# Cross attention's output projection in two halves of channels, the first among the caches of heads 2 and 3

## What was changed

The matrix is packed in two halves of 1024 input channels (heads 0 and 1, heads 2 and 3), four blocks each, a block now holding 512 output channels. The first half is multiplied and added to `X` between the key and value blocks of heads 2 and 3; the second follows behind the last value block. Each bank sums 8 products instead of 16, and `X` is added to 96 times instead of 48. The transposes and the scores of head 3 change places, as do two steps of ScalarE.

```diff
@@ order of the blocks
         plan_v(1, 0, 1, 2, 3)
-        plan_k(3, 0, 1, 2, 3)
-        plan_v(2, 0, 1, 2, 3)
+        plan_h(("co", 0, 0), w_co_d[0])
+        plan_k(3, 0, 1)
+        plan_h(("co", 0, 1), w_co_d[1])
+        plan_k(3, 2, 3)
+        plan_v(2, 0, 1)
+        plan_h(("co", 0, 2), w_co_d[2])
+        plan_v(2, 2, 3)
+        plan_h(("co", 0, 3), w_co_d[3])
         plan_v(3, 0, 1, 2, 3)
-        for j in range(8):
-            plan_h(("co", j), w_co_d[j])
+        for j in range(4):
+            plan_h(("co", 1, j), w_co_d[4 + j])
@@ TensorE
+            def co_block(part, jb):
+
+                slot, hi = h_in(("co", part, jb))
+                w = slot[:, :, :].rearrange("p (c a) n -> p c (a n)", a=2)
+                for j in range(4):
+                    m = jb * 4 + j
+                    for ti, (t0, n) in enumerate(TM):
+                        b = take(("co", part, m, ti), DVE, "co", part, m, ti)
+                        if m == 0:
+                            for hf in range(2):
+                                e.wait_ge(DVE.sem, DVE.at("pv", part * 2 + 1, hf, 2))
+                                e.wait_ge(ACT.sem, ACT.at("pv", part * 2 + 1, hf, 3))
+                            if ti == 2:
+                                e.wait_ge(ACT.sem, ACT.at("ot", part * 2 + 1))
+                        for c in range(8):
+                            t = e.matmul(PS[:, b, 0:n], w[:, c, j * 128:(j + 1) * 128], qc[:, part * 8 + c, t0:t0 + n], start=c == 0, stop=c == 7)
+                        t.then_inc(PE.sem, PE.up("co", part, m, ti))
+                PE.note("h", hi)
@@
             prompt_scores(3)
-            sample_scores(3, 0, 1, 2, 3)
             sample_out(1)
-            sample_values(2, 0, 1, 2, 3)
+            co_block(0, 0)
+            sample_scores(3, 0, 1)
             prompt_transposes(3)
+            co_block(0, 1)
+            sample_scores(3, 2, 3)
+            sample_values(2, 0, 1)
+            co_block(0, 2)
             sample_probs(3)
+            sample_values(2, 2, 3)
             prompt_values(3)
+            co_block(0, 3)
             sample_out(2)
             sample_values(3, 0, 1, 2, 3)
             sample_out(3)
-            for jb in range(8):
...
+            for jb in range(4):
+                co_block(1, jb)
@@ ScalarE
             sample_sums(1)
+            prompt_turned(3)
             sample_exps(3)
-            prompt_turned(3)
@@ VectorE
+            def co_block(part, jb):
+                for m in range(jb * 4, jb * 4 + 4):
+                    for ti, (t0, n) in enumerate(TM):
+                        e.wait_ge(PE.sem, PE.at("co", part, m, ti))
+                        e.tensor_tensor(X[:, m, t0:t0 + n], X[:, m, t0:t0 + n], PS[:, pacc.bank(("co", part, m, ti)), 0:n], ALU.add).then_inc(DVE.sem, DVE.up("co", part, m, ti))
+                    if part == 1:
+                        DVE.note("X", "ffn", m)
+                        if m > 0:
+                            add_squares("ffn", m - 1)
@@
             prompt_softmax(3)
+            co_block(0, 0)
+            prompt_softmax_end(3)
+            co_block(0, 1)
             sample_softmax(3)
-            prompt_softmax_end(3)
+            co_block(0, 2)
             sample_probs(3)
             prompt_out(3)
-            for m in range(16):
...
+            co_block(0, 3)
+            for jb in range(4):
+                co_block(1, jb)
             add_squares("ffn", 15)
@@ host
+def halves(w):
+
+    return np.ascontiguousarray(w.reshape(2, 8, 128, 4, 512).transpose(0, 3, 2, 1, 4)).reshape(8, 128, 16, 256)
...
-        w_co=pack(f(inp["w_co"][0]), 256), ...
+        w_co=halves(f(inp["w_co"][0])), ...
```

More of the change, by code:

```diff
@@ L2416 @@
         w_out=pack(f(inp["w_out"][0]), 256), w_cq=pack(f(inp["w_cq"][0]), 256), w_mk=pack(f(inp["w_mk"][0]), 256), w_mv=pack(f(inp["w_mv"][0]), 256),
-        w_co=pack(f(inp["w_co"][0]), 256), w_up=pack(f(inp["w_up"][0]), 256), w_down=pack(f(inp["w_down"][0]), 256),
+        w_co=halves(f(inp["w_co"][0])), w_up=pack(f(inp["w_up"][0]), 256), w_down=pack(f(inp["w_down"][0]), 256),
     )
```

## What the kernel has to compute

```python
def cross_attn(h, mk, mv, w):
    B, T, _ = h.shape
    q = (h @ w['w_cq']).reshape(B, T, X_HEADS, X_HD)
    s = jnp.einsum('bthd,bnhd->bhtn', q, mk.astype(q.dtype)).astype(jnp.float32) * (X_HD ** -0.5)
    p = jax.nn.softmax(s, axis=-1)
    o = jnp.einsum('bhtn,bnhd->bthd', p.astype(h.dtype), mv.astype(h.dtype)).reshape(B, T, D_MODEL)
    return o @ w['w_co']

# in block():
    x = x + cross_attn(rmsnorm(x, w['g_xattn']), mk, mv, w).astype(x.dtype)
    hf = rmsnorm(x, w['g_ffn'])
    x = x + (jnp.square(jax.nn.relu(hf @ w['w_up'])) @ w['w_down']).astype(x.dtype)
```

## Where the time went without the edit

| what | value |
|---|---|
| time, median of 3 runs | 2472.3 us (2468.15 to 2473.7) |
| the profiled execution: time, span of its slowest core | 2470.5 us, 2469.0 us |
| spans of the 8 cores | 2437.2 to 2469.0 us |
| busy: TensorE, VectorE, ScalarE, GpSimd | 85%, 39%, 26%, 4% |
| chain that ended last | TensorE 70%, DMA 11%, VectorE 9% |
| output projection (L1013) on that chain | 5% |
| mean granted TensorE clock | 0.931 |

### Profiler output for the unedited kernel

One profiled execution on the slowest core, in us unless ns is written; L12 is line 12 of the kernel. 1 busy time (PEld: TensorE's weight loads), 2 busy tenths in 40 slices (PEclk: granted clock), 3 DMA queues, 4 the chain that ended last, 5 costly groups with the idle time before them and its releaser, 6 DMA issues.

```text
span 2469.0 us, 37197 instructions; the slowest of 8 cores (2437.2 to 2469.0 us)
## 1 busy us (share of the span) xinstructions
PE 2092.8 (85%) x14360; PEld 1387.6 (56%) x14360; DVE 956.6 (39%) x1711; ACT 652.7 (26%) x1090; POOL 108.3 (4%) x198
## 2 busy tenths in 40 slices
PE   1877987797878753999886799999999999999993
PEld 0555655564646543666543366666666666666661
DVE  4735554425343432673321133333233333322235
ACT  3445534355343521331111132200120021002110
POOL 1000000000000000000000000000000000000000
PEclk9988988899989886999987899999999999999996
DMA  9465666454322287544789944667666666664425
GB/s 227 84 138 138 138 147 112 89 88 78 69 44 52 43 207 154 119 77 93 131 147 168 162 78 96 134 123 145 127 138 130 129 144 129 124 141 86 77 44 138
DMA packets 70957, 289.29 MB, mean 117 GB/s; under 512 B 13166, under 2 KB 26606, under 8 KB 47362
## 3 DMA queue, kind: packets, MB, share of 16 engines
q0 software_dynamic: 33440, 189.46, 45.0%
q1 hardware_dynamic: 37346, 97.45, 13.6%
HBM read 445.42 MB, written 31.18 MB: 193 GB/s over the span
## 4 chain that ended last, share of the span: by engine, by line
PE 70%; DMA 11%; DVE 9%; ACT 5%; issue 4%; DVEq 0%; SPq 0%; ACTq 0%; POOLq 0%
PE ps L1046 18%; PE ps L1027 18%; PE ps L463 8%; PE ps L878 5%; PE ps L1013 5%; PE ps L859 5%; PE ps L471 3%; DMA o_mv<-ost 3%; DMA stg<-xT 2%; DVE xc L1546 2%; DMA X<-xpT 1%; DMA hs<-cv 1%; PE ps L525 1%; DVE xc L1591 1%; DMA hs<-w_cq 1%
## 5 line engine op out<-in xcount | busy, mean ns | idle before, releaser
L1027 PE MATMUL ps<-hq,hs 128*128 128x347 bf16 (+1 forms) x3072 | 453.9, 311 | 0.0
L1046 PE MATMUL ps<-hG,hs 128*128 128x347 bf16 (+1 forms) x3072 | 453.8, 311 | 0.0
L463 PE MATMUL ps<-xn,hs 128*128 128x347 bf16 (+1 forms) x2256 | 374.7, 328 | 47.7 <-DVE rtail L1565 14.6
L1046 PEld LDWEIGHTS ps<-hG,hs 128*128 128x128 bf16 x3072 | 300.4, 98 | 152.7
L1027 PEld LDWEIGHTS ps<-hq,hs 128*128 128x128 bf16 x3072 | 300.4, 98 | 152.7
L463 PEld LDWEIGHTS ps<-xn,hs 128*128 128x128 bf16 x2256 | 228.7, 103 | 178.4 <-issue 53.9
L1466 ACT ACTIVATE hG<-tmp 128x347 bf16<-128x347 f32 (+1 forms) x192 | 94.5, 493 | 693.8 <-DVE tmp L2156 693.7
L2156 DVE SCALAR_TENSOR_TENSOR tmp<-ps,nsum 128x347 f32<-128x347 f32 (+1 forms) x192 | 99.4, 518 | 311.0 <-PE ps L1027 304.6
L2170 DVE TENSOR_TENSOR X<-X,ps 128x347 f32<-128x347 f32 x144 | 74.3, 516 | 228.0 <-PE ps L1046 228.0
L471 PE MATMUL ps<-hs,xn 128*128 128x256 bf16 x1024 | 127.2, 287 | 9.4 <-ACT uc L1124 6.0
L878 PE MATMUL ps<-hq,hs 128*128 128x347 bf16 (+1 forms) x768 | 119.8, 320 | 13.7 <-DMA hs<-w_cq 10.8
(11 more groups left out here) (365 smaller groups left out, 1924.3 us busy)
## 6 DMA issues: line engine op xcount, KB each, us to landing
hs<-w_in POOLq DMA_DIRECT2D x32, 1024.0 KB, 9.1
hs<-w_up POOLq DMA_DIRECT2D x32, 1024.0 KB, 10.3
hs<-w_down POOLq DMA_DIRECT2D x32, 1024.0 KB, 10.6
stg<-xT SPq DMA_DIRECT2D x32, 520.0 KB, 5.4
hs<-ck POOLq DMA_DIRECT2D x16, 1024.0 KB, 11.1
hs<-cv POOLq DMA_DIRECT2D x16, 1024.0 KB, 19.9
Ut<-s_C SPq DMA_DIRECT2D x32, 512.0 KB, 4.8
o_sC<-Ut SPq DMA_DIRECT2D x32, 512.0 KB, 8.4
```

The lines of the kernel that those rows point to most:

```text
L463: t = e.matmul(PS[:, b, 0:n], slot[:, c, j * 128:(j + 1) * 128], xn_[:, c, t0:t0 + n], start=c == 0, stop=c == 15)
L1027: t = e.matmul(PS[:, b, 0:n], slot[:, c, j * 128:(j + 1) * 128], hq[:, c, t0:t0 + n], start=c == 0, stop=c == 15)
L1046: t = e.matmul(PS[:, b, 0:n], slot[:, c, j * 128:(j + 1) * 128], hG[:, c, t0:t0 + n], start=c == 0, stop=c == 15)
```

## Timing with the edit

Change in run time: -0.6%.

The changed kernel took 2454.9 us (median of 4, 2453.1 to 2457.6) against 2470.2 us for the kernel before: a ratio of 0.994, 95% interval 0.992 to 0.996, or 15.3 us less. Executions in which one die ran at a lower granted clock are left out of all comparisons here.

What follows compares the result with a forecast made beforehand. Loading was taken to bound the stretch before the projection, TensorE the projection. Moving 57.6 us of products, less 24.5 for four blocks' loads and 18 for pauses, left 15 us of gain: 2457.5 us, range 2442 to 2470.

Steps and rivals of the forecast that it cites:

- The stretch was bound by loads, at 6.1 us a block: Before the projection, 1340 to 1380 us: DMA engines full at 172 GB/s; four early blocks delay the second half by 24.5 us.
- The loads would pause: At the first early block: TensorE starts at about 1333, so loads pause from 1341.7 until the block is consumed near 1349.
- Together the pauses cost about 18 us: Ahead of the second half: followed block by block, it starts near 1439 us, 18 us later than the ideal 1421.3.
- A block behind a wait takes 16.9 us in place of 14.4: Projection blocks on TensorE: one that follows a wait takes 16.9 us, not 14.4.
- The strongest way to lose, a clock near half through the stretch: Stretch of the caches: four blocks at 28.8 us make TensorE the limit, about 2490 us; chance of slower 0.07.
- The 48 added additions hide: Projection: the 48 extra additions on VectorE hide behind the products.
- The gain of 15 us reaches the end: Behind the projection: TensorE stays the limit, so the 15 us left of the gain reach the end of the kernel.
- the sum: The forecast's count of the projection's products: 115.1 us in all, 57.6 us per half, 14.4 us per block.

## Review

### Why the prediction was right

The main cause of the 15.3 us: half of the output projection, 57.6 us of TensorE work, moved into a stretch where TensorE had been waiting for cache loads. 26 us of it were given back because four weight blocks, the early blocks, now come ahead of the last caches, and 17.5 us more because the loads stand still while the four slots are full. That leaves 14 us at the start of the second half and 12.6 us at the end of the projection, by distances on each core from the last query product, as means of the cores. With both halves back behind the caches, the split and the reordering kept, the time was that of the kernel before (ratio 0.9994).

Point by point:

- **The stretch was bound by loads, at 6.1 us a block.** Held. With the early blocks loaded but seven eighths of their products left out, the second half started 26.1 us later than the projection had before: 6.5 us for each of the four blocks, 24.5 us forecast for all. A block is 2048 KB as read and 1024 KB as stored, so the 6.12 us of the kernel before are 343 GB/s read. The Trainium skill, "DMA: Bandwidth & Descriptors", Specifications, gives about 358 GB/s as the limit of HBM for one core. Nine blocks in a row of the kernel before stay just under it, but the changed kernel goes above it: its slowest core loaded 208 GB/s as stored, so 416 as read, from 1321 to 1335 us, and there the measurement decides.
- **The loads would pause, because the first early block waits for head 1's sample output behind the exponentials of head 3.** The cause and the end of the pause held, its start didn't. On the slowest core the block's first product was forecast at 1333 us and came at 1332.4; its last was done at 1348.8 (forecast 1349). But the pause was forecast from 1341.7 and began at about 1336, as the three blocks behind the first early block landed 5.1 us apart and not 6.1. The loads stood still for 14 us, twice the 7 forecast, and for 8 to 16 us over the eight cores. Four of the eight cores (1, 3, 4 and 7) had three blocks in a row at 4.9 to 5.2 us each just ahead of the pause; with seven eighths of the early products left out, where the loads don't pause, no core had three at under 5.7. That pausing cores leave more to the others would fit this, but isn't shown. With the sample output taken ahead of the exponentials the block began 4.7 us sooner and the second half 6.0 us sooner.
- **Together the pauses cost about 18 us.** Held in size: 17.5 us, or 19.1 us if the four blocks are counted at the 24.5 us forecast. With the early products all but gone the second half starts 130.0 us behind the last query product, with the four blocks' loads gone 131.7, with both in place 147.5. With two more slots for the early blocks alone, and the same loads and products, it starts at 132.2, so 15.3 of the 17.5 us come from the four slots that loads and products share. On the slowest core the first early block lay in its slot for 28 us, from 1320.9 to 1348.8, and only the last 16.5 us of them were products; the three slots behind it were full after 15. The Trainium skill, "DMA: Bandwidth & Descriptors", Rules for kernel authors, says to issue a DMA early and to wait on it late. The trace agrees, and shows what keeps a kernel from it: the load of 1349.4 us could not be issued until a slot was free, 30 us after the one before it.
- **A block behind a wait takes 16.9 us in place of 14.4.** Held: 16.48 and 16.99 on the slowest core, where the two early blocks without a wait took 14.17 and 14.16. The granted clock shows why: it was 0.50 for the first 4.4 and 5.4 us of the long ones and 1.00 after. Over the eight cores the blocks behind a wait took 15.6 to 17.3 us, but for one of 14.3.
- **The strongest way to lose, a clock near half through the stretch.** It didn't come. From 1340 to 1380 us the granted clock was 0.97 on the slowest core, where it had been 0.66 before, and 0.83 to 0.97 on all cores against 0.66 to 0.87. The added products are what keeps it up: with the same loads and seven eighths of these products left out it was 0.77 and 0.59 from 1340 to 1360 and from 1360 to 1380.
- **The 48 added additions hide.** Held: with both halves behind the caches, which keeps the additions and takes away the gain, the stretch was 1.2 us longer than before. In the second half VectorE is busy for 38.7 us of 59, TensorE for 58.8.
- **The gain of 15 us reaches the end.** The total was hit more exactly than its parts, and that is luck. The stretch was 12.6 us shorter, not 14.8: the four blocks cost 26 us for 24.5, and the second half took 58.7 us (mean of the cores) in place of the 57.6 of the sum. The term that was off is this one: the second half follows a wait too, and the sum gave it no slow start. The profiled executions differ by 17.2 us on the mean of the cores; 3.5 of these lie in the end of the kernel (41.0 us behind the start of the last down product, against 44.5) and 1 ahead of the stretch, neither of which the change touches. The end differs as much between kernels that share it. So some 13 us are shown to be the change's own, and the rest of the 15.3 isn't.

What stays open is which kind of wait lengthens the final stores in some executions, and what made the blocks ahead of the first pause land in 5 us in place of 6.

### What to carry to other kernels

Work moved from behind a load-bound stretch into it gains its own time less the loads that must move with it, and less what the coupling costs. The coupling is counted in slots: write down when each slot is freed and when the next load can be issued. A block that lies in its slot, waiting and worked on, for longer than the slots behind it take to fill stops the loads. Before giving such a move up or taking it as it is, look for buffer space that is free in just that stretch: here the query input's, idle between the last query block and the next norm, gave back 15 us.

### What the runs showed of the hardware

Full loading and full products side by side cost each other nothing that shows: with two more slots, the DMA share was 1.03 at 176 GB/s as stored, while TensorE was busy for all of the 8 us at a clock of 1.00, and early blocks without a wait took 14.2 us in every kernel that had all their products. Loads that took 6.1 us a block in the kernel before (172 GB/s as stored) ran for 14 us at 208 GB/s on one core of the changed kernel. And the end of the kernel, the same in all of them, took between 41.0 and 50.0 us on the mean of the cores from one profiled execution to the next, which is as large as the effect of a small change; a distance between two events on each core separated kernels that differ by 6 us where the intervals of their times met.
